# Moving the slot lists, the row table and one set of selections in the first experts of a mixture-of-experts stage

## The edit

In the VectorE program of one expert, `row_table` moves from expert 2, behind `hidden`, to expert 1, right behind `slot_lists`. In expert 1 the `selections` for pair 2 move from ahead of `slot_lists` to the end of the expert, behind `out_rows`, where the odd experts after it have theirs. The programs of the other engines stay as they are.

```diff
@@ -1895,8 +1895,6 @@
                 g, q = e // PICK, e % PICK
                 if e != 1:
                     hidden(l, e)
-                if e == 2:
-                    row_table(l)
                 wait_full(dve, ("ht", l, e))
                 if e > 0:
                     wait_full(dve, ("dn", l, e - 1))
@@ -1905,14 +1903,14 @@
                     hidden(l, 1)
                 take_pick(l, g + 1, q)
                 if e == 1:
-                    selections(l, g + 2)
                     slot_lists(l)
+                    row_table(l)
                 if e == 3:
                     gate_values(l)
                 if e == 4:
                     late_gates(l)
                 out_rows(l, e)
-                if e > 1 and q == PICK - 1 and g + 2 < NE // PICK:
+                if q == PICK - 1 and g + 2 < NE // PICK:
                     selections(l, g + 2)
```

## The program it belongs to

```python
def hier_moe(h, router_group, router_expert, w_gate, w_up, w_down):
    ...
    gate = g_gate * jax.nn.softmax(e_val, axis=-1)
    expert = g_idx * EXPERTS_PER_GROUP + e_idx
    ...
    def expert_block(args):
        toks, e = args
        xb = x_pad[toks]
        hb = jax.nn.silu(xb @ w_gate[e]) * (xb @ w_up[e])
        return hb @ w_down[e]
    ...
    y = jax.ops.segment_sum(y_blocks.reshape(P, D).astype(f32) * slot_w[:, None], slot_tok, num_segments=T + 1)[:T]
```

## Baseline

| what | value |
|---|---|
| time, median of 3 runs (lowest, highest) | 1589.15 us (1588.87, 1592.92) |
| profiled execution: its own time; its span | 1592.92 us; 1591.2 us |
| TensorE matmuls busy, share of the span | 1540.1 us, 97% |
| VectorE busy, share of the span | 553.2 us, 35% |
| weight loads issued by the sync engine (queue 1) | 462.51 MB, 70.5% of 16 DMA engines |
| DMA rate at 322 to 326, 326 to 330, 330 to 334 us | 390, 375, 414 GB/s |
| DMA rate and share at 420 to 700 us | 426 GB/s, 1.01 |
| chain of waits, layer 1: TensorE without a gap; next two long waits | 1114.57 to 1436.58 us; issue 2.43 us at 1436.58, weight DMA 37.67 us at 1476.20 |
| granted TensorE clock, 290 to 420 us | 1.00 |

### One profiled run, no edit

How to read it: one execution, slowest core, us unless ns; L and a number is a source line. 1 busy time by engine, 2 the same in 40 slices (tenths; PEclk the granted TensorE clock), 3 DMA queues, 4 the chain that set the end, 5 groups by cost and what they waited for, 6 DMA issues and landing times.

```text
span 1591.2 us, 26973 instructions
## 1 busy us (share of the span) xinstructions
PE 1540.1 (97%) x11592; PEld 793.3 (50%) x11592; DVE 553.2 (35%) x1277; ACT 346.0 (22%) x577; POOL 211.1 (13%) x256
## 2 busy tenths in 40 slices
PE   7999999999999999898999999999999999999987
PEld 4444555544444444443566666646544444444442
DVE  4222635322222222225244444445322222222225
ACT  3131621010000000003444555432010000000003
POOL 5000000000000000000244444420010000000000
PEclk9999999999999999999999999999999999999999
DMA  8621056999999999997421112115999999999996
GB/s 301 248 75 53 27 224 260 401 413 427 427 426 426 427 427 426 427 420 308 182 84 54 54 60 94 61 45 233 359 408 428 427 426 426 427 426 427 426 421 257
DMA packets 59403, 472.22 MB, mean 297 GB/s; under 512 B 12929, under 2 KB 12937, under 8 KB 31376
## 3 DMA queue, kind: packets, MB, share of 16 engines
q1 hardware_dynamic: 54336, 462.51, 70.5%
q0 software_dynamic: 4800, 7.87, 1.3%
q10 hardware_dynamic: 144, 0.05, 0.0%
HBM read 452.03 MB, written 24.27 MB: 299 GB/s over the span
## 4 chain that ended last, share of the span: by engine, by line
PE 49%; DMA 3%; DVE 1%; issue 1%; ACT 1%; POOLq 0%; SPq 0%; DVEq 0%; ACTq 0%
PE ps L828 13%; PE ps L663 11%; PE ps L1069 11%; PE ps L843 6%; PE ps L628 3%; DMA sb_ring<-in_w_up_dram 2%; PE ps L1087 2%; DMA sb_ring<-expert_rows 1%; PE ps L834 1%; PE ps L993 0%; PE ps L1128 0%; DVE sb_h L2033 0%; PE ps L1004 0%; ACT sb_work L1203 0%; PE ps L1096 0%
## 5 line engine op out<-in xcount | busy, mean ns | idle before, releaser
L828 PE MATMUL ps<-sb_ring,sb_work 128*56 128x512 f32 x2048 | 453.2, 595 | 18.3 <-issue 15.2
L828 PEld LDWEIGHTS ps<-sb_ring,sb_work 128*56 128x56 f32 x2048 | 147.6, 130 | 310.6 <-issue 310.3
L843 PE MATMUL ps<-sb_ring,sb_work 128*56 128x512 f32 x1024 | 230.9, 593 | 0.6 <-DMA sb_ring<-in_w_down_dram 0.6
L663 PE MATMUL ps<-sb_work,sb_h 128*64 128x112 f32 x4096 | 223.8, 263 | 0.0
L663 PEld LDWEIGHTS ps<-sb_work,sb_h 128*64 128x64 f32 x4096 | 206.1, 139 | 34.3 <-issue 30.8
L1491 POOL DMA_INDIRECT expert_rows<-sb_work,sb_ri x60 | 54.9, 915 | 1118.3 <-DVE sb_work L1883 720.5
L1874 DVE TENSOR_TENSOR sb_work<-sb_work,ps 56x512 f32<-56x512 f32 x64 | 70.0, 1093 | 322.3 <-ACT sb_work L1306 322.2
L1069 PE MATMUL ps<-sb_work,sb_ring 128*128 128x512 f32 x384 | 172.3, 603 | 2.0 <-ACT sb_work L1203 2.0
L1306 ACT ACTIVATE sb_work<-ps 56x512 f32<-56x512 f32 x64 | 37.7, 589 | 437.4 <-PE ps L828 437.4
L843 PEld LDWEIGHTS ps<-sb_ring,sb_work 128*56 128x56 f32 x1024 | 67.2, 130 | 113.4 <-issue 112.3
L1321 ACT ACTIVATE sb_work<-ps 56x512 f32<-56x512 f32 x60 | 35.5, 591 | 393.1 <-PE ps L843 355.4
(11 more groups left out here) (240 smaller groups left out, 1214.3 us busy)
## 6 DMA issues: line engine op xcount, KB each, us to landing
sb_ring<-in_w_down_dram SPq DMA_DIRECT2D x62, 2048.0 KB, 25.4
sb_ring<-in_w_gate_dram SPq DMA_DIRECT2D x54, 2048.0 KB, 21.9
sb_ring<-in_w_up_dram SPq DMA_DIRECT2D x54, 2048.0 KB, 26.4
sb_ring<-in_w_gate_dram SPq DMA_DIRECT2D x18, 1024.0 KB, 25.4
sb_ring<-in_w_up_dram SPq DMA_DIRECT2D x18, 1024.0 KB, 27.8
sb_ring<-in_c_w_in_dram SPq DMA_DIRECT2D x8, 2048.0 KB, 12.0
sb_ring<-in_ab_w_in_dram SPq DMA_DIRECT2D x5, 2048.0 KB, 15.1
expert_rows<-sb_work SPq DMA_DIRECT2D x2, 4096.0 KB, 20.4
```

The costliest lines, as they stand in the source:

```text
L663: mm = nc.tensor.matmul(dst[64 * z:64 * z + 64], a[:, 64 * z:64 * z + 64], b, start=start, stop=stop)
L828: mm = nc.tensor.matmul(dst[64 * z:64 * z + CAP, :], me["xgT"][:, j, c, q * CAP:(q + 1) * CAP], wblock(slots[z], NC)[:, c, :], start=(c == ...
L843: mm = nc.tensor.matmul(dst[64 * z:64 * z + CAP, :], src[:, c * CAP:(c + 1) * CAP], wblock(slots[2], FC)[:, c, z * 512:(z + 1) * 512], sta ...
```

## Forecast, written ahead of the run

The prediction took the expert weight stream and its ring slots, freed by TensorE, as the bound. Of a 4.0 us wait a layer it counted 3 lost, twice: 1589.2 + 6 = 1595.2 us, between 1591.8 and 1598.3.

## On the chip

The edit cost 0.65% of the run time.

| kernel | median (lowest to highest) | ratio to before, 95% interval |
|---|---|---|
| before, beside the changed one | 1589.01 us (1588.42 to 1592.92) | |
| changed | 1600.35 us (1598.77 to 1601.44) | 1.0065 [1.0047, 1.0084] |

The change makes the kernel slower by 0.65%, 10.3 us by the ratio, 11.3 us by the medians; 1595.2 us was forecast, in a range that ended at 1598.3.

The account below looks back on a forecast made before the run.

Parts of the forecast that it names:

- The wait and the direction: Ahead of pair 2's pick, TensorE stands for row table, output copy and selections: 4.0 us a layer; slower, chance 0.75.
- the lateness of TensorE: At the pick for pair 2 in expert 2: TensorE stands 4.0 us a layer, 8 us in all.
- The cover by the queue: Weight loads after expert 2's pick: earlier transfers hide part of the delay, so 3 us of the 4 are lost.
- a store of 1 to 2 us: Earlier transfers queued ahead of the down load issued at 317.66 us, said to cover part of the delay: 1 to 2 us.
- the stream: Expert weight loads in both mixture stages: DMA engines full from the third expert on, at about 426 GB/s.
- 2 x 3 us: Loss in the two layers: 3 us of each 4 us wait reach the end, 6 us added to 1589.2.
- a full pass of the wait: Both layers' waits at expert 2 reach the end uncovered: 8 us in all, time written as 1597.3 us.
- The rival that the prediction named: At expert 2, the queue covers the wait nearly whole: under 1.5 us a layer lost, 1591 us; same, chance 0.22.

## Afterwards

### Why the prediction missed, point by point

The main cause: the 0/1 selection matrices for pair 2 (experts 4 and 5) were put behind the row table, which VectorE reads from a TensorE product, the slot table; so they come only when TensorE has done the slot table, and TensorE wants them as its next work, to gather the pair's rows (the pick). In each layer TensorE stood 3.79 us (3.75 in layer 1) and then ran its pick at a lowered clock, and was 5.45 us late at expert 3 (5.58 in layer 1); the weight loads that it releases came late into a DMA queue that held about 1 us, some 5 us of streaming were lost in each of the two layers (5.1 in layer 0), and the kernel took 1.0065 times as long (10.3 us; 1600.35 against 1589.01 us). With the selections alone put back ahead of the slot lists it took 1591.21 us, ratio 0.9999 [0.9984, 1.0013]; with the row table alone put back into expert 2, 1589.54 us, ratio 0.9987 [0.9973, 1.0001]; the kernel before, run beside these two, took 1590.99 us. Neither half shows a loss by itself; the two together, in this order, do.

- **The wait and the direction were right.** The prediction read from the order of work that the pick must wait for row table, output copy and selections in a row, and put the wait at 4.0 us by their durations; it was 3.79. The new wait of the transpose for the hidden rows, which come behind the row table too, was not foreseen; it shows only with the selections back ahead (1.22 us) and changed nothing that the time shows.
- **The step that failed first is the lateness of TensorE: 4.0 us a layer was taken, 5.45 measured.** The prediction counted the wait alone, and put the slower pick behind it at nothing without a reason. After the wait the first 40 pick records took 3.61 us in place of 2.1, with a granted clock of 0.57 over the stretch in place of 1.00. When 34 matmuls filled the wait, the pick took 2.14 us at a granted clock of 1.00, though the selections came no sooner and VectorE worked beside it as much. The Trainium skill says in "TensorE: Matmul & The Clock Gate", Part 1, that "the default state is throttled, and activity releases the throttle"; the trace agrees, 0.57 after the idle wait and 1.00 after the filled one.
- **The cover by the queue was mis-sized too: 1 us of 4 was taken as covered, about 0.4 of 5.45 was, by the transfers missed.** The prediction read the landing time of 9.1 us, took off 4.9 us of transfer and some 2 of start-up, and called the rest, 2.2 us, a store of 1 to 2 us. With the queue empty a 2 MB load landed after 7.9 us, so 3.0 us came on top of the transfer and 1.2 us stood ahead of that load. But TensorE stays late for every load behind it, and a few microseconds later the rate before had fallen to 375 GB/s: the stream, which the prediction held to be full from the third expert on, moved 399 GB/s at 318 to 334 us and not 426, so there was less to draw on than at that one load. That the low point of the store is what counts is argued from these rates, not shown by a run of its own. The DMA missed 5.1 us of transfers.
- **Both errors point the same way:** 2 x 3 us became about 2 x 5.1 us, some 1.45 us a layer by the lateness and 0.65 by the cover, and the time fell outside the range. Its upper end had been set near a full pass of the wait without the clock, 8 us on 1589.2 (1597.2 us; the prediction wrote 1597.3).
- **The rival that the prediction named, that the queue covers the wait nearly whole, did not come true at expert 2 and holds further on.** A wait of 3.64 us with a slow pick behind it (3.41 us for its first 40 records), put at expert 20 of the unchanged kernel, showed no cost: 1589.6 us, ratio 0.9992 [0.9976, 1.0008], with loads that landed after 32.2 us and a rate of 427 GB/s throughout. An expert takes TensorE 13.9 us, and its 6 MB take 14.8 us at 426 GB/s, so the loads that TensorE releases pile up in the queue as the stage goes on; at expert 2 they had not yet done so.

### What to carry to other kernels

An operand that another engine wants next should not stand behind an instruction that waits for that engine: check for each moved block what it waits for, and what of the later work on its engine is awaited elsewhere. When an engine that frees buffers is made late, its cost is what the transfer queue lacks at that moment, so compare the landing times of the next loads, not of the first alone, with that of the same load into an empty queue; nearly the same wait cost about 5 us a layer at expert 2 and nothing that the time shows at expert 20. And count a TensorE wait of some microseconds with the slower matmuls behind it.

### What the runs showed of the hardware

- The clock costs more than the wait alone. After six TensorE waits of 3.6 to 3.8 us (both layers of two executions of the changed kernel, and both layers with the wait at expert 20) the next 40 records took 2.9 to 4.0 us in place of 2.1 every time, at granted clocks of 0.72 to 0.50; in two of the six the 24 records behind them were slow too (1.9 and 2.0 us in place of 1.4). After waits of 0.5 and 1.22 us the matmuls were not slower.
- Behind waits of lengths between these the clock may be lower or not, with the same instructions. After a wait of 2.02 us just ahead of each stage, which all these kernels have, the 64 records of a pick took 4.95 us in layer 0 of the profiled execution of before (granted clock 0.70 at 269.3 to 275 us) and 3.29 in that of the changed kernel (1.00). After a wait of 3.1 us near the end of layer 1 the next 48 records took 12.21 us in that of before and 10.51 in that of the changed kernel:

```profile
269.33 4.95 PE L663 MATMUL ps<-sb_work,sb_h 128*64 128x112 f32 x64
1545.23 12.21 PE L828 MATMUL ps<-sb_ring,sb_work 128*56 128x512 f32 x48 [3.10 <-issue]
```

```profile
269.36 3.29 PE L663 MATMUL ps<-sb_work,sb_h 128*64 128x112 f32 x64
1553.27 10.51 PE L828 MATMUL ps<-sb_ring,sb_work 128*56 128x512 f32 x48 [3.09 <-issue]
```

  Each is worth 1.7 us, and both reach the end of their stage: in the kernel with the row table back in expert 2, where these two stretches took 3.29 and 10.51 us, layer 0's stage is 1.7 us shorter than in before (457.5 against 459.2 us) and layer 1's is 1.9 us shorter from expert 2 on (426.6 against 428.5 us). Together they are 3.4 of the 3.9 us by which the two profiled spans lie closer (7.4 us apart) than the medians (11.3): before's profiled execution, at 1592.92 us, was the longest of its runs.
